# Waits of the vector engine for its own instructions, carried by the instruction instead of standing before it, in a two-layer hybrid decoder on eight cores

## The chip, the cores and the metric

The kernel runs on the 8 cores of one Trainium2 chip. Each core takes one of the 8 sequences of the batch with all weights and shares nothing with the others, so all cores run the same program at the same time. A core has TensorE (PE in the rows; its weight loads are PEld), the vector engine (DVE), ScalarE (ACT), GpSimd (POOL), which here only starts weight transfers, and SyncE (SP). The metric is the device time in microseconds of the slowest core; less is better.

## The reference

Two layers, each on a sequence of 2048 tokens of width 1024. Three causal mixers read one projection; then come an output projection, a gated feed-forward part with a causal convolution behind its up-projection, and a gated per-layer embedding.

```python
def layer(x, p, ...):
    z = rmsnorm(x) @ w_in                          # 1024 -> 3072
    # A: conv of width 4, RG-LRU (a linear recurrence), times gelu(gate), head norm
    u = causal_dwconv(a_u, rg_conv_w) + rg_conv_b
    h = scan(a, beta * ig * u);  y_a = head_rmsnorm(h * gelu(a_gate))
    # B: HGRN2, chunks of 64 tokens with a carried state S, head norm, times silu(g)
    S_new = exp(G_last) * S + einsum(k * exp(G_last - G), v)
    # C: short gated convolution of width 3
    y_c = head_rmsnorm(c_b * causal_dwconv(c_c * c_v, sc_conv_w))
    x = x + concat(y_a, y_b, y_c) @ w_out
    g, u = split(causal_dwconv(rmsnorm(x) @ w_up, conv_w))   # 1024 -> 2 * 2816, width 3
    x = x + (silu(g) * u) @ w_down
    x = x + sigmoid(x @ w_gate) * (p @ w_proj)
```

## The kernel before

Channels lie on the 128 partitions, tokens along the free dimension, 512 tokens to a tile: 4 tiles a layer, 8 in all (`NTL`). Each tile has a mixer stage M and a feed-forward stage F. The order is written out by hand (`schedule()`): the M stage of a tile runs between the pieces of the F stage of the tile before it, on every engine in the same order. The first M stage has no F beside it, and the last F stage has no M beside it. Every engine works through its own queue in order; engines wait for each other, and for themselves, by semaphores.

In a steady tile the up-projection (22 groups j of 256 columns, each two halves of 8 matmuls) runs between the 24 column groups of the mixer's input projection, two or three groups j in a step; the down-projection runs between the steps of the mixer's chain. PSUM has three banks for M (`accM`), two for F (`accF`) and three for the HGRN2 output.

For every half of a group j, ScalarE copies the up-projection from PSUM to `pre` (L501 is its helper), with two tokens carried over in `fcar`. The vector engine then makes the convolution of width 3 in three instructions: a multiplication for the first tap (TENSOR_SCALAR, L775) and two multiply-adds (SCALAR_TENSOR_TENSOR, L771), each of which reads what the one before has written (`cv`). ScalarE takes silu of the first half, and the vector engine multiplies the halves into `a_buf` (L768). All of these buffers but `a_buf` and `fcar` are parts of `sb_fbuf`.

The vector engine does not wait by itself until its last result is written, so the program has it wait: `step` counts finished instructions in the semaphore `s_own["dve"]`, and `e.wait_ge(s_own["dve"], own)` is an instruction of its own in the queue that waits for that count:

```python
step(ts(c_[:], p_[:, 2:TT + 2], pc(l, "ffn_cw", 88 + ci), None, ALU.mult))
e.wait_ge(s_own["dve"], own)
step(stt(c_[:], p_[:, 1:TT + 1], pc(l, "ffn_cw", 44 + ci), c_[:], ALU.mult, ALU.add))
e.wait_ge(s_own["dve"], own)
stt(c_[:], p_[:, 0:TT], pc(l, "ffn_cw", ci), c_[:], ALU.mult, ALU.add).then_inc(s_cv, 1)
```

The same pattern is in the RG-LRU convolution (`rg_conv`, four taps in `rU`, followed by a cumulative scan for HGRN2, L862), in the short convolution (`sc_conv`, `sb_tmF`), before the copy of the last HGRN2 state into `Sst` (L911) and behind the RG-LRU scan (L922), where the last column is copied into `hst` (L926) and the result is multiplied by the gate. Where an instruction waits both for its own engine and for another, two separate waits stand before it.

Of the kernel before, what the change touches and what calls it, by code (L numbers as in the profile page):

```python
# [9 lines left out]
ALU = mybir.AluOpType  # L10
# [87 lines left out]
def _build():  # L98
# [69 lines left out]
    def flat(w):  # L168
        return w.rearrange("p c t -> p (c t)")
# [587 lines left out]
    def dve_program():  # L757
# [42 lines left out]
        def stage_m(t):  # L800
# [35 lines left out]
            def rg_conv(c):  # L836
                u = blk(rU, c)
                e.wait_ge(s_ev, ev(t, c))
                step(ts(u, au[:, c, 3:TT + 3], pc(l, "rg_cw", 9 + c), pc(l, "rg_cb", c), ALU.mult, ALU.add))
                for tap in (2, 1, 0):  # L840
                    e.wait_ge(s_own["dve"], own)
                    i_ = stt(u, au[:, c, tap:tap + TT], pc(l, "rg_cw", 3 * tap + c), u, ALU.mult, ALU.add)
                    step(i_) if tap > 0 else i_.then_inc(s_rgu, 1)

            def sc_conv(c):
# [3 lines left out]
                for tap in (1, 0):  # L849
                    e.wait_ge(s_own["dve"], own)  # L850
                    step(stt(u[:], ccv[:, c, tap:tap + TT], pc(l, "sc_cw", 2 * tap + c), u[:], ALU.mult, ALU.add))
                e.wait_ge(s_own["dve"], own)
# [46 lines left out]
            for c in range(3):  # L899
# [3 lines left out]
                for ch in range(8):  # L903
                    before = Sst[:, c, :] if ch == 0 else states[:, 64 * ch - 64:64 * ch]
                    if ch > 0:
# [3 lines left out]
                             ALU.mult, ALU.add))  # L909
                e.wait_ge(s_own["dve"], own)  # L910
                step(e.tensor_copy(out=Sst[:, c, :], in_=states[:, 448:512]))  # L911
                e.tensor_copy(out=Sbf[:, c, 1:8, :],
# [11 lines left out]
            yield  # L924
            e.wait_ge(s_own["dve"], own)
            step(e.tensor_copy(out=hst[:], in_=rU[:].rearrange("p (c t) -> p c t", c=3)[:, :, TT - 1]))  # L926
            e.wait_ge(s_own["dve"], own)
            tt(rU[:], rU[:], flat(gg[:]), ALU.mult).then_inc(s_rgh, 1)
            e.wait_ge(s_scr, 3 * t + 3)
# [21 lines left out]
        def stage_f(t):  # L951
# [19 lines left out]
            for j in range(FC):  # L971
                for half in range(2):
# [7 lines left out]
                    step(ts(c_[:], p_[:, 2:TT + 2], pc(l, "ffn_cw", 88 + ci), None, ALU.mult))  # L980
                    e.wait_ge(s_own["dve"], own)
                    step(stt(c_[:], p_[:, 1:TT + 1], pc(l, "ffn_cw", 44 + ci), c_[:], ALU.mult, ALU.add))
                    e.wait_ge(s_own["dve"], own)
                    stt(c_[:], p_[:, 0:TT], pc(l, "ffn_cw", ci), c_[:], ALU.mult, ALU.add).then_inc(s_cv, 1)
                e.wait_ge(s_sil, FC * t + j + 1)
# [192 lines left out]
```

## Time and profile before

| | |
|---|---|
| time, median of 3 runs (lowest to highest) | 2196.05 us (2195.89 to 2201.59) |
| profiled execution, slowest core (7) | span 2259.3 us, granted TensorE clock 0.877 |
| profiled execution, core 0 | span 2193.7 us, granted clock 0.913 |
| core 0: TensorE busy | 1732.6 us, 79% |
| core 0: vector engine busy | 1410.2 us, 64%, 2367 instructions |
| core 0: ScalarE busy | 1072.9 us, 49% |

The span is from the first to the last instruction of a core. The profiled execution's own time is that of its slowest core. In it, cores 6 and 7 had a lower granted clock than the six others, so core 0 is the one that is read. Waits are not counted as instructions nor as busy time. A released engine's row ends with the idle time before it and who ended it.

### The profile page before, as it was taken

What the parts mean: (1) busy time and instruction counts of PE and PEld (TensorE: products, weight loads), DVE (VectorE), ACT (ScalarE), POOL (GpSimd) and SP (SyncE); (2) the same over time, 40 slices, a digit from 0 to 9 for tenths busy, and PEclk for the clock granted to TensorE, in tenths of its full rate; (3) what the DMA queues carried; (4) which work ended last, traced back from release to release, by engine and by line L of the source; (5) the groups of instructions that cost most, each with busy time, mean ns of one, the idle gap of its engine ahead of it and who ended that gap; (6) DMA issues with size and microseconds to landing.
All of it is one profiled execution on the core that took longest, in us unless ns stands there. A gap on an engine that the chain in (4) does not pass through costs nothing.

```text
span 2259.3 us, 32477 instructions; the slowest of 8 cores (2188.3 to 2259.3 us)
## 1 busy us (share of the span) xinstructions
PE 1828.4 (81%) x9008; PEld 791.7 (35%) x9008; DVE 1412.4 (63%) x2367; ACT 1078.8 (48%) x2176; POOL 257.7 (11%) x486
## 2 busy tenths in 40 slices
PE   2657977899778997779977799688977799687885
PEld 0322433334333343324433244233433244232331
DVE  1364786356863668646775477756786477757825
ACT  2545655255453555435553365445645365444514
POOL 0100110111110111101111011111111011010110
PEclk9858998778987789877898899899989999898996
DMA  8715974657656675557755588376955688474684
GB/s 214 109 21 83 149 115 74 109 101 125 102 87 103 105 130 90 95 97 118 131 84 90 93 146 140 65 129 98 150 94 87 113 135 144 71 131 84 109 132 150
DMA packets 80064, 248.55 MB, mean 110 GB/s; under 512 B 8464, under 2 KB 11152, under 8 KB 79888
## 3 DMA queue, kind: packets, MB, share of 16 engines
q0 software_dynamic: 70432, 229.01, 62.0%
q1 hardware_dynamic: 9456, 17.44, 2.6%
q8 instruction: 79, 1.29, 0.2%
q14 instruction: 97, 0.79, 0.1%
HBM read 467.02 MB, written 8.39 MB: 210 GB/s over the span
## 4 chain that ended last, share of the span: by engine, by line
PE 62%; DVE 20%; issue 8%; ACT 7%; DMA 2%; DVEq 1%; SPq 0%; ACTq 0%; POOLq 0%
PE ps_accF L275 38%; PE ps_accM L275 23%; DVE sb_fbuf L771 6%; ACT sb_fbuf L501 2%; DVE sb_hyF L771 2%; DVE sb_rU L771 2%; DVE sb_tmF L768 2%; DVE sb_fbuf L862 1%; DVE sb_rU L922 1%; ACT L501 1%; DVE sb_rI L768 1%; DMA sb_wbf<-w 1%; ACT sb_tqM L501 1%; DMA sb_x_res<-x 1%; DVE sb_fbuf L775 1%
## 5 line engine op out<-in xcount | busy, mean ns | idle before, releaser
L275 PE MATMUL ps_accF<-sb_hyF,sb_wbf 128*128 128x512 bf16 x3328 | 801.3, 402 | 67.6 <-DVE sb_hyF L771 39.8
L771 DVE SCALAR_TENSOR_TENSOR sb_fbuf<-sb_fbuf,sb_par 128x512 bf16<-128x512 bf16 x704 | 529.2, 752 | 75.5 <-DVE sb_fbuf L771 1.8
L275 PEld LDWEIGHTS ps_accF<-sb_hyF,sb_wbf 128*128 128x128 bf16 x3328 | 337.1, 102 | 517.8 <-issue 255.9
L1041 POOL DMA_DIRECT2D sb_wbf<-w x472 | 250.7, 533 | 1931.0 <-PE ps_accF L275 1341.5
L275 PE MATMUL ps_accM<-sb_hyM,sb_wbf 128*128 128x512 bf16 x1856 | 456.7, 406 | 17.4 <-DVE sb_hyM L771 16.3
L275 PE MATMUL ps_accF<-sb_a_buf,sb_wbf 128*128 128x512 bf16 x1408 | 357.7, 410 | 11.6 <-DVE sb_a_buf L768 5.9
L501 ACT ACTIVATE sb_fbuf<-ps_accF 128x512 bf16<-128x512 f32 x352 | 207.8, 590 | 239.7 <-PE ps_accF L275 239.2
L275 PEld LDWEIGHTS ps_accM<-sb_hyM,sb_wbf 128*128 128x128 bf16 x1856 | 190.9, 103 | 269.2 <-issue 120.5
L775 DVE TENSOR_SCALAR sb_fbuf<-sb_fbuf,sb_par 128x512 bf16<-128x512 bf16 x352 | 123.1, 350 | 162.6 <-ACT sb_fbuf L501 161.1
L275 PEld LDWEIGHTS ps_accF<-sb_a_buf,sb_wbf 128*128 128x128 bf16 x1408 | 143.4, 104 | 201.2 <-issue 71.9
L501 ACT ACTIVATE sb_fbuf<-sb_fbuf 128x512 bf16<-128x512 bf16 (+1 forms) x192 | 131.1, 683 | 151.7 <-DVE sb_fbuf L771 149.9
L501 ACT ACT_TABLE_LOAD x83 | 106.5, 1283 | 59.4 <-PE ps_accF L275 29.7
L501 ACT ACTIVATE sb_tqM<-sb_x_res 128x512 bf16<-128x512 f32 x96 | 55.0, 620 | 122.4 <-PE ps_accM L275 105.7
L768 DVE TENSOR_TENSOR sb_tmF<-sb_a_buf,ps_accF 128x512 f32<-128x512 bf16 x64 | 43.6, 681 | 96.0 <-PE ps_accF L275 72.9
L275 PE MATMUL ps_accM<-sb_hyM,sb_wgt 128*128 128x512 bf16 x48 | 19.5, 461 | 97.2 <-ACT sb_rA L501 72.1
L501 ACT ACTIVATE sb_fcar<-sb_fbuf 128x2 bf16<-128x2 bf16 x352 | 71.6, 203 | 52.6 <-ACT sb_fbuf L501 1.3
L771 DVE SCALAR_TENSOR_TENSOR sb_hyF<-sb_x_res,sb_par,sb_tmF 128x512 bf16<-128x512 f32 x64 | 43.1, 746 | 85.2 <-ACT sb_tmF L501 85.2
L768 DVE TENSOR_TENSOR sb_x_res<-sb_x_res,ps_accF 128x512 f32<-128x512 f32 x64 | 43.6, 681 | 80.1 <-PE ps_accF L275 80.1
L275 PE MATMUL ps_accM<-sb_tqM,sb_onesD 128*128 128x512 bf16 x96 | 44.7, 494 | 58.4 <-ACT sb_tqM L501 56.3
L768 DVE TENSOR_TENSOR sb_x_res<-sb_x_res,ps_accM 128x512 f32<-128x512 f32 x64 | 44.0, 688 | 75.8 <-PE ps_accM L275 75.8
L768 DVE TENSOR_TENSOR sb_a_buf<-sb_fbuf 128x512 bf16<-128x512 bf16 x176 | 75.1, 426 | 22.9 <-ACT sb_fbuf L501 6.1
L771 DVE SCALAR_TENSOR_TENSOR sb_hyM<-sb_x_res,sb_par,sb_rA 128x512 bf16<-128x512 f32 x64 | 43.1, 746 | 62.5 <-ACT sb_rA L501 62.5
(105 smaller groups left out, 1394.9 us busy)
## 6 DMA issues: line engine op xcount, KB each, us to landing
sb_wbf<-w POOLq DMA_DIRECT2D x344, 512.0 KB, 6.0
sb_wbf<-w POOLq DMA_DIRECT2D x128, 352.0 KB, 5.0
out<-sb_x_res SPq DMA_DIRECT2D x32, 256.0 KB, 3.5
sb_x_res<-x SPq DMA_DIRECT2D x3, 2048.0 KB, 16.5
sb_x_res<-x SPq DMA_DIRECT2D x8, 256.0 KB, 23.6
sb_pT<-p POOLq DMA_DIRECT2D x8, 256.0 KB, 11.4
sb_wgt<-w_gates POOLq DMA_DIRECT2D x2, 192.0 KB, 6.4
sb_smask<-cst SPq DMA_DIRECT2D x1, 256.0 KB, 3.5
```

The costliest lines, as they stand in the source:

```text
L275: return e.matmul(out, lhsT, rhs, start=start, stop=stop, skip_group_check=skip)
L501: return e.activation(out=out, in_=in_, func=func, **kw)
L768: return e.tensor_tensor(out=out, in0=in0, in1=in1, op=op)
L771: return e.scalar_tensor_tensor(out=out, in0=in0, scalar=scalar, in1=in1, op0=op0, op1=op1)
L775: return e.tensor_scalar(out=out, in0=in0, scalar1=s1, scalar2=None, op0=op0)
L862: e.tensor_tensor_scan(out=blk(hG, c), data0=smask[:], data1=blk(hT, c), initial=0.0, op0=ALU.mult, op1=ALU.add).then_inc(s_G, 1)
L922: step(e.tensor_tensor_scan(out=blk(rU, c), data0=blk(rC, c), data1=blk(rI, c), initial=hst[:, c:c + 1], op0=ALU.mult, op1=ALU.add))
L1041: e.dma_start(out=wbf[sl][:, 0:n], in_=src).then_inc(s_wld[sl], 16)
```

## The change

In five places, the separate wait for the vector engine's own count is taken out of the queue, and the instruction behind it carries the same wait for the same value (`._wait_ge`). The places are the later taps of the three convolutions, the copy of the last state, and the two instructions behind the RG-LRU scan. Which instructions run, on what data and in which order stays as it was on every engine. Own waits elsewhere, and all waits for other engines, remain separate instructions; so do the own waits between the HGRN2 state updates.

```diff
 # rg_conv
                 for tap in (2, 1, 0):
-                    e.wait_ge(s_own["dve"], own)
-                    i_ = stt(u, au[:, c, tap:tap + TT], pc(l, "rg_cw", 3 * tap + c), u, ALU.mult, ALU.add)
+                    i_ = stt(u, au[:, c, tap:tap + TT], pc(l, "rg_cw", 3 * tap + c), u, ALU.mult, ALU.add)._wait_ge(s_own["dve"], own)
                     step(i_) if tap > 0 else i_.then_inc(s_rgu, 1)
 # sc_conv
                 for tap in (1, 0):
-                    e.wait_ge(s_own["dve"], own)
-                    step(stt(u[:], ccv[:, c, tap:tap + TT], pc(l, "sc_cw", 2 * tap + c), u[:], ALU.mult, ALU.add))
+                    step(stt(u[:], ccv[:, c, tap:tap + TT], pc(l, "sc_cw", 2 * tap + c), u[:], ALU.mult, ALU.add)._wait_ge(s_own["dve"], own))
 # state of HGRN2
-                e.wait_ge(s_own["dve"], own)
-                step(e.tensor_copy(out=Sst[:, c, :], in_=states[:, 448:512]))
+                step(e.tensor_copy(out=Sst[:, c, :], in_=states[:, 448:512])._wait_ge(s_own["dve"], own))
 # behind the RG-LRU scan
-            e.wait_ge(s_own["dve"], own)
-            step(e.tensor_copy(out=hst[:], in_=rU[:].rearrange("p (c t) -> p c t", c=3)[:, :, TT - 1]))
-            e.wait_ge(s_own["dve"], own)
-            tt(rU[:], rU[:], flat(gg[:]), ALU.mult).then_inc(s_rgh, 1)
+            step(e.tensor_copy(out=hst[:], in_=rU[:].rearrange("p (c t) -> p c t", c=3)[:, :, TT - 1])._wait_ge(s_own["dve"], own))
+            tt(rU[:], rU[:], flat(gg[:]), ALU.mult)._wait_ge(s_own["dve"], own).then_inc(s_rgh, 1)
 # feed-forward convolution
                     step(ts(c_[:], p_[:, 2:TT + 2], pc(l, "ffn_cw", 88 + ci), None, ALU.mult))
-                    e.wait_ge(s_own["dve"], own)
-                    step(stt(c_[:], p_[:, 1:TT + 1], pc(l, "ffn_cw", 44 + ci), c_[:], ALU.mult, ALU.add))
-                    e.wait_ge(s_own["dve"], own)
-                    stt(c_[:], p_[:, 0:TT], pc(l, "ffn_cw", ci), c_[:], ALU.mult, ALU.add).then_inc(s_cv, 1)
+                    step(stt(c_[:], p_[:, 1:TT + 1], pc(l, "ffn_cw", 44 + ci), c_[:], ALU.mult, ALU.add)._wait_ge(s_own["dve"], own))
+                    stt(c_[:], p_[:, 0:TT], pc(l, "ffn_cw", ci), c_[:], ALU.mult, ALU.add)._wait_ge(s_own["dve"], own).then_inc(s_cv, 1)
```

## Rows read from the trace of the kernel before

**Rows 1.** List of cores: span, granted TensorE clock.
```profile
core 0: 2193.7 us, clock 0.913
...
core 7: 2259.3 us, clock 0.877
```

**Rows 2.** Page of core 0: busy us; costliest groups (count, busy us, mean ns, idle before).
```profile
PE 1732.6 (79%) x8842; PEld 770.4 (35%) x9008; DVE 1410.2 (64%) x2367; ACT 1072.9 (49%) x2176; POOL 257.5 (12%) x486
...
L771 DVE SCALAR_TENSOR_TENSOR sb_fbuf<-sb_fbuf,sb_par 128x512 bf16<-128x512 bf16 x704 | 529.0, 751 | 75.5 <-DVE sb_fbuf L771 1.8
```

**Rows 3.** Chain of waits, core 0, 1262 us: start, length; DVEq is a separate wait.
```profile
1262.20 0.37 DVE sb_fbuf L775
1262.57 0.03 issue
1262.60 0.02 DVEq L981
...
1262.66 0.76 DVE sb_fbuf L771
```

**Rows 4.** Timeline, vector engine, core 0, last feed-forward stage: start, length, instruction.
```profile
2001.82 0.35 DVE L775 TENSOR_SCALAR sb_fbuf<-sb_fbuf,sb_par 128x512 bf16<-128x512 bf16 x1
2002.27 1.61 DVE L771 SCALAR_TENSOR_TENSOR sb_fbuf<-sb_fbuf,sb_par 128x512 bf16<-128x512 bf16 x2
2003.80 0.35 DVE L775 TENSOR_SCALAR sb_fbuf<-sb_fbuf,sb_par 128x512 bf16<-128x512 bf16 x1
...
2006.30 0.35 DVE L775 TENSOR_SCALAR sb_fbuf<-sb_fbuf,sb_par 128x512 bf16<-128x512 bf16 x1
```

**Rows 5.** Waits of the vector engine, core 0: us in total, times, longest.
```profile
DVE sb_hyM L768 <- DVE sb_hyF L771: 4.1, 24, 0.2
```

**Rows 6.** Timeline, vector engine, core 0, a steady tile; idle time before in brackets.
```profile
1262.20 0.35 DVE L775 TENSOR_SCALAR sb_fbuf<-sb_fbuf,sb_par 128x512 bf16<-128x512 bf16 x1 [1.59 <-ACT sb_fbuf L501]
...
1273.17 0.35 DVE L775 TENSOR_SCALAR sb_fbuf<-sb_fbuf,sb_par 128x512 bf16<-128x512 bf16 x1 [1.91 <-ACT sb_fbuf L501]
...
1332.74 0.35 DVE L775 TENSOR_SCALAR sb_fbuf<-sb_fbuf,sb_par 128x512 bf16<-128x512 bf16 x1 [1.66 <-ACT sb_fbuf L501]
...
1410.01 1.76 DVE L768 TENSOR_TENSOR sb_rU<-sb_rU,sb_gg 128x1536 f32<-128x1536 f32 x1
```

**Rows 7.** Timeline, ScalarE, core 0, the same tile.
```profile
1268.90 0.63 ACT L501 ACTIVATE sb_fbuf<-sb_fbuf 128x512 bf16<-128x512 bf16 x1 [1.62 <-DVE sb_fbuf L771]
```

**Rows 8.** Timeline, TensorE, core 0, the same tile.
```profile
1278.01 3.61 PE L275 MATMUL ps_accF<-sb_hyF,sb_wbf 128*128 128x512 bf16 x15 [1.26 <-ACT sb_fbuf L501]
...
1364.02 0.58 PE L275 MATMUL ps_accM<-sb_hyM,sb_wgt 128*128 128x512 bf16 x1 [9.06 <-ACT sb_rA L501]
...
1397.14 0.59 PE L275 MATMUL ps_accM<-sb_tqM,sb_cbf 128*128 128x512 bf16 x1 [3.99 <-DVE sb_Sbf L912]
...
1413.60 1.44 PE L275 MATMUL ps_accM<-sb_gg,sb_cbf 128*128 128x512 bf16 x3 [6.24 <-ACT sb_gg L501]
```

**Rows 9.** Stretches, core 0: length, each engine's busy us, clock, DMA share, GB/s.
```profile
1997.33:2087.27 89.94, 71.71 (x314) 29.85 (x319) 79.41 (x140) 44.38 (x135) 10.05 (x19) 1.00 0.72 109
1332.74:1358.73 25.99, 18.47 (x81) 7.83 (x81) 23.49 (x37) 12.01 (x27) 3.69 (x7) 0.95 0.66 99
1262.20:1277.29 15.09, 14.50 (x66) 6.27 (x65) 11.64 (x20) 10.65 (x26) 2.11 (x4) 1.00 1.03 151
```

**Rows 10.** Timeline, TensorE, core 0, first tile.
```profile
116.22 1.44 PE L275 MATMUL ps_accM<-sb_cbf,sb_hyM 128*128 128x128 bf16 x12 [3.35 <-DVE sb_hyM L768]
```

**Rows 11.** Timeline, TensorE, core 0, last feed-forward stage; 20 rows repeat this pattern.
```profile
2009.86 3.61 PE L275 MATMUL ps_accF<-sb_hyF,sb_wbf 128*128 128x512 bf16 x16 [0.87 <-ACT sb_fbuf L501]
```

**Rows 12.** Chain of waits, core 0, longest pieces: start, length, count.
```profile
1220.54 5.40 DVE sb_hyF L771 x8
...
1476.27 5.40 DVE sb_hyF L771 x8
```

## The prediction

> **What bounds the kernel now.** I read the list of cores first. Cores 6 and 7 had a lower TensorE clock in the profiled execution, and core 7, whose page is printed, took 2259.3 us; core 0, at 0.913, took 2193.7 us [rows 1]. The median of the runs shown is 2196.05 us, 2.35 us over core 0's span. So every row below is core 0's, the sum is made against its 2193.7 us, and the gain is then taken off the median.
>
> The busy line says TensorE 79%, the vector engine 64% [rows 2]. Neither share says what an own wait costs; that depends on the stage, so I read in turn the chain of waits, the timelines of the vector engine, ScalarE and TensorE, and a table of stretches. The picture is this. While up-projection and the mixer's input projection are interleaved, TensorE is nearly always busy and the vector engine has time to spare. Where the vector engine falls behind, TensorE stands idle and every nanosecond between two of its dependent instructions is on the path. Those places come below.
>
> **What the change removes.** No arithmetic, no DMA, no order. 848 separate waits leave the vector engine's queue: per tile 88 in the feed-forward convolution (two before the two later taps, two halves, 22 column groups: the 704 instructions of [rows 2]), 9 in the RG-LRU convolution, 4 in the short convolution, 3 before the state copy, 2 behind the RG-LRU scan, times 8 tiles. Each wait now rides on the instruction behind it. Nothing new is queued behind a waiting instruction: the separate wait stopped the same queue at the same place.
>
> **The price of one.** The chain of waits shows one link whole [rows 3]. The first tap ends at 1262.57; the wait is recorded 0.03 us later and lasts 0.02; 0.04 later the second tap starts, at 1262.66. So a link costs 0.09 here, 0.10 by starts and durations in [rows 4] (first tap 2001.82 plus 0.35, second at 2002.27): about 0.035 until the semaphore is seen, 0.065 for the wait instruction and for bringing the next one forward. Two separate waits in a row leave more: before the mixer's gated product stand an own wait and a satisfied wait, and the idle time there is 4.1 us over 24, 0.17 each [rows 5]. So a separate wait costs 0.07 us even when it is satisfied.
>
> The trace holds no instruction that carries its wait, so the price has two ends. Upper: the whole 0.07 goes and the gap falls from 0.10 to about 0.03, as soon as the semaphore is seen. Lower: nothing goes. I suppose that a carrying instruction stands ready in the queue when its semaphore comes, so that the recorded 0.02 of the wait goes, and most of the 0.04 behind it; releasing it must take something, for which there is no row. I allow 0.02 for that and take a saving of **0.05 us a link**, nearer the upper end because the row of two waits shows the price of such an instruction directly. The Trainium skill (Perfetto Trace Analysis, Per-engine timelines) likewise draws an instruction of this engine as decoded before it waits; no row here shows it, as none carries a wait.
>
> The Trainium skill (VectorE: DVE Perf Modes, the section on the DRAIN you can't avoid) says that a chain of dependent copies with a semaphore after each took the same time as one with a semaphore after the last only, so that the semaphore costs nothing extra; by that rule the sum would be zero. The trace does not bear it out for a separate wait: a dependent second tap starts 0.10 us after the first one ends, while the first tap of the other half, which need not wait for it, starts 0.08 us before its predecessor ends (2003.80 against 2002.27 plus 1.61) [rows 4].
>
> **How many links are on the path.** Four places in each steady tile (read in the tile from 1220 to 1476 us), and the last feed-forward stage.
> - First, the step with three up-projection groups. The vector engine gets its input late at 1262.20 and works without a pause; ScalarE, whose silu of the second group waits for the vector engine, starts it at 1268.90 (six links), loads a table, evicts, and hands on at 1273.17; two links later the next silu may start, and the evictions behind it let TensorE go on at 1278.01 after 1.26 us of idleness [rows 6 to 8]. 8 links; 8 times 0.07 is 0.56, less than the 1.26 idle, so all of it counts.
> - Second, the end of the up-projection and the RG-LRU convolution. From 1332.74 [rows 6] to the end of the last cumulative scan at 1358.73 the vector engine works through. Three groups are 12 links, three convolutions 9: 21. It is busy for 23.49 of the 25.99 us [rows 9], and the 2.50 left are accounted for: 21 links and the 3 gated products, at 0.10 each, make 2.4. So nothing else is waited for on the way. TensorE stands 9.06 us before 1364.02 for the gates that come after this [rows 8].
> - Third, the states: one link before the copy of each of three blocks; TensorE waits 3.99 us, until 1397.14, for the cast behind the last. 3 links [rows 8].
> - Fourth, the RG-LRU output: the state's copy and the product at 1410.01; TensorE waits 6.24 us, until 1413.60, for ScalarE's square of that product. 2 links [rows 6, 8].
>
> That is 34 a tile. The short convolution's four do not count in a steady tile: TensorE has down-projection matmuls to do meanwhile. Seven tiles have all four places: 238. The first tile has no feed-forward stage beside it: 9, 3 and 2, and 2 of the short convolution, since TensorE there stands 3.35 us, until 116.22, for a product behind it [rows 10]: 16.
>
> The last feed-forward stage has no mixer beside it, and there the vector engine's throughput sets the time although the chain of waits, followed backwards, walks through TensorE. One group takes 4.48 us (2001.82 to 2006.30) [rows 4], in which TensorE works 3.61 and stands 0.87, waiting for ScalarE, which waits for the vector engine [rows 11]. From 1997.33 to 2087.27 that repeats 20 times, at full clock and with DMA engines 72% busy [rows 9]. Four links a group are 80 links; a group would shorten by at most 4 times 0.07 = 0.28, well within the 0.87.
>
> Sum: 238 + 16 + 80 = **334 of the 848 links**; the other 514 are hidden behind TensorE's matmuls in the interleaved phase, and would bring 514 times 0.05 = 25.7 us more if that cover were gone. 334 times 0.05 is 16.7 us: core 0's span goes to 2177.0, the median to **2179.3 us**. Late next is in each place the same chain, a little earlier; in the interleaved phase TensorE.
>
> **Rivals.**
> - *The whole price goes.* 334 times 0.07 = 23.4 us: 2172.7. For it: the two-wait row. Against: releasing a queued instruction for nothing.
> - *Others take over.* In the three-group step the DMA engines' busy share is 1.03 [rows 9], so that weights may come late when TensorE asks sooner; and in the last stage ScalarE, in the same loop, may hold the pace. Without the 56 links of the first place and half of the 80, 238 links are left: 11.9 us, 2184.2. Against: TensorE waits there for ScalarE, not for weights, in every row read.
> - *Nothing happens.* The carried wait is treated at the queue's head just like a separate one, the link stays at 0.10, and the time at 2196. The 0.07 of a satisfied wait speaks against it. It is what would have to hold here for the Trainium skill's rule on the DRAIN (VectorE: DVE Perf Modes) to decide.
> - *Slower.* The release of an instruction that carries its wait takes longer than the separate wait did. It is decided at the same 334 links: at a gap of 0.12 the kernel is 6.6 us slower (0.3%, about what a measurement of this kernel can tell from no change), and at the 0.17 of two waits 23.4 us, 2219. Nothing in the trace speaks for it but the lack of any carried wait to read.
>
> **Chances and range.** The forecast (2176 to 2185, a link 0.033 to 0.06 cheaper) 0.45; the whole price (2170 to 2176) 0.20; others take over (up to 2190) 0.15; nothing 0.14; slower 0.06. The first three are faster by over 0.3%: 0.80. Leaving out 0.20, nothing and slower, gives a range of 2170 to 2192.
>
> **What will show it.** A second tap should start about 0.05 us after the first one ends instead of 0.10; the group of the last feed-forward stage should take 4.28 us instead of 4.48, with TensorE idle 0.67 instead of 0.87; the distance of two normalisations of the feed-forward input (1220.54 to 1476.27, 255.7 us [rows 12]) should fall by 34 times 0.05 = 1.7, to 254.0. The gaps with two separate waits, of which none is folded, should stay at 0.17. If the link stays at 0.10, the price was wrong; if it shrinks and the tile does not, the count of links was; a new wait of TensorE for weights in the interleaved phase would mean the second rival.

## The result, and the profile after

The changed kernel takes **2167.66 us** (median, 2166.14 to 2168.50), the kernel before 2195.97 beside it: a ratio of 0.9869, 95% interval 0.9851 to 0.9886. It is 28.3 us faster, by 1.3%. The forecast was 2179.3, the range 2170 to 2192: the direction was right, the gain 11.6 us larger than forecast and the time just outside the range. Some executions have a lower granted clock on one half of the chip, whatever the kernel: the ratios here and below, and on one chip the medians of cores 0 to 3, which alone are compared there, are formed from the others, all other medians from all.

The list of cores, span and granted clock of each (compare [rows 1]):
```profile
core 0: 2164.7 us, clock 0.919
core 1: 2154.0 us, clock 0.922
core 2: 2165.1 us, clock 0.919
```
The page's busy line and its group of the two later taps (core 2, the slowest, whose page is printed; compare [rows 2]; count, busy us, mean ns, idle before):
```profile
PE 1741.0 (80%) x9008; PEld 770.3 (36%) x9008; DVE 1410.8 (65%) x2367; ACT 1074.4 (50%) x2176; POOL 258.2 (12%) x486
...
L771 DVE SCALAR_TENSOR_TENSOR sb_fbuf<-sb_fbuf,sb_par 128x512 bf16<-128x512 bf16 x704 | 529.2, 752 | 24.9
```
The 704 taps take 752 ns, before on core 0 751: the instructions themselves are what they were. The idle time in front of them fell from 75.5 to 24.9 us, by 50.6, or 0.072 each. The chain of waits shows one link, first tap to second, without the separate wait of [rows 3] (core 0; start, length):
```profile
1254.32 0.37 DVE sb_fbuf L775
1254.68 0.03 issue
1254.71 0.76 DVE sb_fbuf L771
```
What is left between two dependent instructions is the 0.03 that before passed until the wait was recorded. From instruction to instruction the gap is 0.035 (24.9 us over 704 taps) instead of 0.104 (two taps of 0.752 in 1.61 us [rows 4]): a link costs **0.069 us** less, the whole price of the separate wait. The waits of the vector engine show that the places with two separate waits, which nobody touched, stay at 0.17 [rows 5]:
```profile
DVE sb_hyM L768 <- DVE sb_hyF L771: 4.2, 24, 0.2
```
In the last feed-forward stage, the vector engine and then TensorE (core 0; start, length, idle time before in brackets):
```profile
1983.36 0.35 DVE L775 TENSOR_SCALAR sb_fbuf<-sb_fbuf,sb_par 128x512 bf16<-128x512 bf16 x1
1983.74 1.54 DVE L771 SCALAR_TENSOR_TENSOR sb_fbuf<-sb_fbuf,sb_par 128x512 bf16<-128x512 bf16 x2
1985.19 0.35 DVE L775 TENSOR_SCALAR sb_fbuf<-sb_fbuf,sb_par 128x512 bf16<-128x512 bf16 x1
...
1987.57 0.35 DVE L775 TENSOR_SCALAR sb_fbuf<-sb_fbuf,sb_par 128x512 bf16<-128x512 bf16 x1
```
```profile
1986.78 3.40 PE L275 MATMUL ps_accF<-sb_hyF,sb_wbf 128*128 128x512 bf16 x15 [0.60 <-ACT sb_fbuf L501]
```
A group takes 4.21 us (1983.36 to 1987.57) where it took 4.48 [rows 4]: four links of 0.069, not of 0.05. TensorE stands 0.60 a group, not 0.87 [rows 11].

TensorE in a steady tile of core 0, at the places that the prediction named (compare [rows 8]):
```profile
1269.58 3.61 PE L275 MATMUL ps_accF<-sb_hyF,sb_wbf 128*128 128x512 bf16 x15 [0.88 <-ACT sb_fbuf L501]
...
1354.15 0.58 PE L275 MATMUL ps_accM<-sb_hyM,sb_wgt 128*128 128x512 bf16 x1 [8.85 <-ACT sb_rA L501]
...
1386.53 0.58 PE L275 MATMUL ps_accM<-sb_tqM,sb_cbf 128*128 128x512 bf16 x1 [3.92 <-DVE sb_Sbf L909]
1402.61 1.44 PE L275 MATMUL ps_accM<-sb_gg,sb_cbf 128*128 128x512 bf16 x3 [6.10 <-ACT sb_gg L501]
```
The same four waits end, each shorter: 1.26 to 0.88, 9.06 to 8.85, 3.99 to 3.92, 6.24 to 6.10. No new wait has taken their place. The two normalisations of the feed-forward input, from which a steady tile is measured (chain of waits; compare [rows 12]):
```profile
1212.63 5.40 DVE sb_hyF L771 x8
...
1465.20 5.40 DVE sb_hyF L771 x8
```
252.57 us apart, where they were 255.73: 3.2 us a tile, not the 1.7 forecast, and more than the 34 links of the tile are worth at the full price (34 x 0.069 = 2.3). One tile is a small sample: from the first tap of a tile to that of the next, the first six tiles of core 0 take 255.6 to 256.6 us before and 252.2 to 253.7 after, but for one of 258.3. Still, more than the links has been gained, and the table of stretches shows what. The same matmuls behind the gates' wait, before and then after (core 0; start and end, length, busy us of TensorE and its weight loads, the vector engine, ScalarE, GpSimd, granted clock, DMA share, GB/s):
```profile
1364.02:1378.92 14.90, 14.85 (x82) 6.54 (x83) 10.73 (x16) 8.82 (x14) 1.20 (x3) 0.81 0.32 47
```
```profile
1354.15:1368.45 14.30, 14.24 (x82) 6.40 (x83) 10.60 (x15) 8.83 (x14) 1.21 (x3) 0.84 0.29 52
```
82 matmuls take 14.24 us instead of 14.85. TensorE works nearly without a pause in both stretches; what differs is the clock granted after its pause of 9 us, 0.84 in the mean instead of 0.81 (of the two levels, it is more of the stretch at 2.4 GHz and less at 1.2). And over the whole program, core 1, before and after:
```profile
0.00:2300.00 2300.00, 1751.12 (x9008) 771.39 (x9008) 1410.45 (x2367) 1073.59 (x2176) 257.57 (x486) 0.92 0.70 108
```
```profile
0.00:2300.00 2300.00, 1730.82 (x9008) 768.04 (x9008) 1410.38 (x2367) 1074.62 (x2176) 258.43 (x486) 0.93 0.64 108
```
The same 9008 matmuls take 20.3 us less on that core. So the span has to be read in two parts: the time in which TensorE works, and the rest, its pauses. As a mean over the cores of which all 9008 matmuls are recorded (cores 1 to 5 before, 1 to 5 and 7 after), the matmuls' time went from 1748.1 to 1736.7 (**-11.4 us**), the pauses from 443.1 to 422.8 (**-20.4**). A link cannot shorten a matmul, so what the links give is looked for in the pauses: 20.4 us would be 296 links of 0.069.

The two parts are not quite independent. In the profiled execution of the kernel before, core 7 was granted 0.877, and its matmuls took 80.3 us longer than the mean of cores 1 to 5, its pauses 12.2 us less (1828.4 and 430.9): other engines go on while TensorE works more slowly. By this one comparison some seventh of any extra matmul time comes off the pauses, which is an estimate.

### The profile page after: what moved, and what is told of

The parts are those of the page before. It is cut to its first block, busy times and chain, and to the rows that moved or that the text cites. A ratio compares the mean times of both kernels' runs of the same rounds, so it can differ in the third digit from the quotient of the medians.

```text
span 2165.1 us, 31629 instructions; the slowest of 8 cores (2154.0 to 2165.1 us)
## 1 busy us (share of the span) xinstructions
PE 1741.0 (80%) x9008; PEld 770.3 (36%) x9008; DVE 1410.8 (65%) x2367; ACT 1074.4 (50%) x2176; POOL 258.2 (12%) x486
## 4 chain that ended last, share of the span: by engine, by line
PE 59%; DVE 22%; issue 8%; ACT 7%; DMA 2%; DVEq 1%; SPq 0%; ACTq 0%; POOLq 0%
PE ps_accF L275 36%; PE ps_accM L275 23%; DVE sb_fbuf L771 7%; DVE sb_hyF L771 2%; DVE sb_rU L771 2%; ACT sb_fbuf L501 2%; DVE sb_tmF L768 2%; DVE sb_fbuf L775 1%; ACT L501 1%; DVE sb_fbuf L860 1%; DVE sb_rU L919 1%; DVE sb_rI L768 1%; DMA sb_x_res<-x 1%; ACT sb_tqM L501 1%; DMA sb_wbf<-w 1%
## 5 line engine op out<-in xcount | busy, mean ns | idle before, releaser
L275 PE MATMUL ps_accF<-sb_hyF,sb_wbf 128*128 128x512 bf16 x3328 | 754.5, 385 | 68.8 <-DVE sb_hyF L771 45.5
L771 DVE SCALAR_TENSOR_TENSOR sb_fbuf<-sb_fbuf,sb_par 128x512 bf16<-128x512 bf16 x704 | 529.2, 752 | 24.9
L275 PEld LDWEIGHTS ps_accF<-sb_hyF,sb_wbf 128*128 128x128 bf16 x3328 | 326.2, 99 | 483.5 <-issue 116.1
L275 PE MATMUL ps_accM<-sb_hyM,sb_wbf 128*128 128x512 bf16 x1856 | 428.1, 388 | 17.4 <-DVE sb_hyM L771 16.3
L275 PEld LDWEIGHTS ps_accM<-sb_hyM,sb_wbf 128*128 128x128 bf16 x1856 | 184.1, 100 | 247.8 <-issue 41.3
L501 ACT ACT_TABLE_LOAD x83 | 106.5, 1283 | 55.1 <-PE ps_accF L275 24.3
## 6 DMA issues: line engine op xcount, KB each, us to landing
sb_pT<-p POOLq DMA_DIRECT2D x8, 256.0 KB, 11.6
```

Source lines behind the costliest of these rows:

```text
L275: return e.matmul(out, lhsT, rhs, start=start, stop=stop, skip_group_check=skip)
L501: return e.activation(out=out, in_=in_, func=func, **kw)
L771: return e.scalar_tensor_tensor(out=out, in0=in0, scalar=scalar, in1=in1, op0=op0, op1=op1)
```

## Experiments

The table gives for each kernel how many own waits the instruction carries (of 848), its median and that of the kernel before beside it, the ratio with its 95% interval, and for the profiled execution the matmuls' time and the pauses, as above. The kernel before has one profile for all rows; on the chips of e1 to e14 the mean span of its cores, in the runs of the ratios, was 2190.4 to 2191.8 us at a granted clock of 0.914, as in cores 1 to 5 of that profile (2191.2, 0.914). The kernels with filling come later.

| kernel | carried | median, before | ratio | matmuls | pauses |
|---|---|---|---|---|---|
| before | 0 | 2195.97 | 1 | 1748.1 | 443.1 |
| changed | 848 | 2167.66, 2195.97 | 0.9869 [0.9851, 0.9886] | 1736.7 | 422.8 |
| e1, each wait twice | 0 | 2226.91, 2194.33 | 1.0147 [1.0132, 1.0162] | 1758.1 | 464.2 |
| e2, a second, earlier wait | 848 | 2163.47, 2194.33 | 0.9863 [0.9850, 0.9876] | 1735.9 | 423.1 |
| e3, last stage alone | 88 | 2187.17, 2194.33 | 0.9971 [0.9959, 0.9982] | 1747.3 | 436.4 |
| e4, other groups alone | 448 | 2194.07, 2194.33 | 1.0004 [0.9994, 1.0014] | 1752.2 | 438.0 |
| e5, six groups alone | 168 | 2194.50, 2198.12 | 0.9985 [0.9973, 0.9997] | 1754.6 | 434.6 |
| e6, mixer alone | 144 | 2196.09, 2198.12 | 0.9989 [0.9969, 1.0009] | 1758.6 | 435.3 |
| e7, all of the vector engine | all | 2156.81, 2198.12 | 0.9816 [0.9803, 0.9830] | 1754.3 | 398.5 |
| e8, and of ScalarE | all | 2154.40, 2198.12 | 0.9810 [0.9796, 0.9823] | 1758.5 | 387.1 |
| e10, without the mixer | 704 | 2188.76, 2194.78 | 0.9976 [0.9965, 0.9986] | 1762.9 | 422.1 |
| e11, without the other groups | 400 | 2180.40, 2194.78 | 0.9937 [0.9924, 0.9949] | 1749.1 | 426.8 |

**e1: every own wait twice.** The price of a link, with the sign turned.
```
+ e.wait_ge(s_own["dve"], own)
  e.wait_ge(s_own["dve"], own)
```


> The kernel before, with each of the 848 own waits standing twice in the queue, the second already satisfied when it is reached. Theory A (every separate wait instruction that stands behind the semaphore's arrival costs 0.069 us, so that the gap between dependent instructions is 0.035 plus 0.069 for each): the gap rises from 0.104 to 0.173 and the kernel is slower than before by about as much as the change made it faster, 23 to 29 us, so about 2219 to 2225. Rival B (the gain came from the queue running on ahead while an instruction waits, and a satisfied wait costs nothing): the gap stays 0.104 and the time 2196.

Measured: 32.6 us slower, beyond the 23 to 29 expected. The vector engine's timeline in the last feed-forward stage (core 0):
```profile
2014.18 0.35 DVE L780 TENSOR_SCALAR sb_fbuf<-sb_fbuf,sb_par 128x512 bf16<-128x512 bf16 x1 [4.73 <-ACT sb_fbuf L501]
2014.70 0.75 DVE L776 SCALAR_TENSOR_TENSOR sb_fbuf<-sb_fbuf,sb_par 128x512 bf16<-128x512 bf16 x1 [0.17 <-DVE sb_fbuf L780]
2015.63 0.75 DVE L776 SCALAR_TENSOR_TENSOR sb_fbuf<-sb_fbuf,sb_par 128x512 bf16<-128x512 bf16 x1 [0.17 <-DVE sb_fbuf L776]
```
0.17 between two dependent taps, where one wait leaves 0.10 and a carried one 0.035: every separate wait that the queue comes to late costs the same 0.069, whether it is the one that holds or is satisfied already. The pauses grow by 21.1 us, as much as the change shortens them; the matmuls take 10.0 us more, which the expectation had no term for.

**e2: the instruction carries its wait, and a separate wait for one count earlier stands ahead.** As many instructions in the queue as before, but that wait is met while the instruction ahead still runs.
```
+ e.wait_ge(s_own["dve"], max(own - 1, 1))
  stt(...)._wait_ge(s_own["dve"], own)
```


> The changed kernel, with a separate own wait put back before each of the 848 instructions that carry one, but for the count of one instruction earlier, so that the queue has as many wait instructions as before and the separate one is passed while the instruction ahead still runs. Theory A (a wait costs only where it stands behind the arrival of the semaphore that releases the path): the gap stays 0.035 and the time 2168. Rival C (each instruction in the queue costs its 0.069 us wherever it stands, and the change won by having 848 fewer): the gap goes back to 0.104 and the time to 2196.

Measured: 0.9863, the changed kernel's ratio within the intervals. The gap stays 0.03 (core 0, last feed-forward stage):
```profile
1980.36 0.35 DVE L779 TENSOR_SCALAR sb_fbuf<-sb_fbuf,sb_par 128x512 bf16<-128x512 bf16 x1
1980.74 1.54 DVE L775 SCALAR_TENSOR_TENSOR sb_fbuf<-sb_fbuf,sb_par 128x512 bf16<-128x512 bf16 x2
```
So it is not the number of instructions that costs. A separate wait adds nothing that can be seen when it is passed while the engine is busy, and costs 0.069 when the next instruction stands behind it.

**e3: the last feed-forward stage alone.**
```
+ if place == "ff" and t == NTL - 1:
+     return make()._wait_ge(s_own["dve"], own)
+ e.wait_ge(s_own["dve"], own)
```


> Only the 88 waits of the last feed-forward stage, which has no mixer beside it, are carried. Theory A (the vector engine's throughput sets the pace of all 22 groups): each group takes 4.20 instead of 4.48 us, TensorE's pause falls from 0.87 to 0.59, and the kernel is 5.5 to 6.1 us faster than before. Rival D (only the links on the chain of waits as printed, 22 here, count): 1.5 us. Rival E (weights for the down-projection and the per-layer gate come late behind a faster stage and give it back): under 2 us, with longer waits of TensorE for weights behind the stage.

Measured: 6.4 us by the ratio, 7.2 by the medians, with pauses 6.7 shorter; 22 groups of four links are 88 x 0.069 = 6.1. The rivals, 1.5 and under 2, are out. The prediction counted 80 of these. This stage runs at full clock [rows 9], and there the price and the count alone make the sum (the matmuls' time differs by 0.8).

**e4, e5, e6: the other parts, each alone.** With e3 they are the whole change. The condition of e3's diff becomes, in turn:
```
e4: place == "ff" and t < NTL - 1 and j not in (8, 9, 10, 19, 20, 21)
e5: place == "ff" and t < NTL - 1 and j in (8, 9, 10, 19, 20, 21)
e6: place != "ff"
```


> Only the waits of those 16 of 22 feed-forward groups in the first seven tiles are carried that the prediction called hidden behind TensorE's matmuls: 448 of the 848. Theory A as predicted: no difference, within 0.1%. Rival F (some of them were on the path, as the changed kernel's trace suggests with 0.3 to 0.4 us a tile between group 9 and group 18): 2 to 3 us faster. Rival G (all of them count at 0.069): 31 us.

> Only the waits of the six feed-forward groups 8 to 10 and 19 to 21 of the first seven tiles are carried: 168 of the 848, of which the prediction counted 20 of 24 a tile on the path. Theory A (0.069 us a link, 140 links, nothing else): 9.7 us faster. Rival H (TensorE, evictions or half-clock matmuls limit it to the 1.1 us a tile that these groups gained in the changed kernel's trace): 7.5 us. Rival I (a shorter pause of TensorE also brings matmuls back from half clock, so that the gain is larger than the links): over 11 us.

> Only the 144 waits of the mixer are carried (RG-LRU convolution, short convolution, last state, behind the RG-LRU scan), none of the feed-forward part. Theory A (0.069 us for each of the 114 links counted, 14 a tile and two of the first): 7.9 us faster. Rival J (only the strictly serial stretch of the RG-LRU convolution counts, 9 a tile): 5.0 us. Rival K (all 144 count, and half-clock matmuls come back with a shorter idle time): 10 us or more.

Measured: 0.3, 3.6 and 2.0 us faster by the medians; the intervals of e4 and e6 include 1. For e5 and e6 no expectation held, and e4's "no difference" holds for the time but not for the pauses. With e3 it is some 12 us; the whole gives 28. The table says where it went: each of the three shortens the pauses (by 5.1, 8.5 and 7.8 us) and lengthens the matmuls' time (by 4.1, 6.5 and 10.5; e6's profiled execution was 3.3 us longer than the mean of its runs, so some 7 is the better estimate there). With e3 the pauses of the parts add up to 28.1 us, more than the 20.4 of the whole; the matmuls' time to +20.3 instead of -11.4. It is the clock, not the pauses, by which the whole is more than its parts. One correction to the parts: by the timeline of [rows 6] the first place works on groups 6 and 7 and the first half of 8, so six of its eight links lie in e4 and only two in e5. Counted links are then 42 in e4, 98 in e5, 114 in e6 and 80 in e3.

**e7, e8: every wait ahead of an instruction of the vector engine is carried by it (the last of them, where there are several), then those of ScalarE too.** Here waits for other engines are folded as well.
```
- def dve_program():   e = nc.vector
+ def dve_program():   e = Carry(nc.vector)   # keeps waits back, hands the last to the next instruction
```


> Every instruction of the vector engine carries the last of the waits that stand before it, own or of another engine; only where several stand, the earlier ones stay separate. Theory A (0.069 us for each wait behind which the path goes on): beyond the changed kernel the 21 state updates a tile on the path (168, 11.6 us), the 22 gated products of the last feed-forward stage and three a tile of the others (3 us), and the waits for other engines on the path (some 10 a tile, 5 us): 2145 to 2152 in the level where the kernel before takes 2195. The gap between two state updates falls from 0.104 to 0.035 and that behind two waits from 0.173 to 0.104. Rival L (only own waits are cheaper when carried, since a wait for another engine is released by a late semaphore anyway): 2155.

> As the run with every last wait of the vector engine carried, and ScalarE's last waits carried too. Theory A (a separate wait of ScalarE costs about what two of them stand apart in its chain, 0.06 us, wherever the path goes through it): some 40 such places a tile, 15 to 20 us less than with the vector engine alone, so 2125 to 2137. Rival M (ScalarE's waits are mostly hidden, as its idle time is spent waiting for others): within 5 us of the run with the vector engine alone.

Measured: 41 and 44 us faster. The pauses fall by 44.6 and 56.0, more than the time: the matmuls take 6.2 and 10.4 us longer. e7 misses its 2145 to 2152 and lies near the rival's 2155, but not for the rival's reason: its pauses are 24.3 us shorter than the changed kernel's, where the expected terms make 20, and its matmuls take 17.6 us more. e8 is 2.4 us below e7, as its rival expected (within 5) and not 15 to 20; ScalarE's waits still shorten the pauses by 11.4.

**e10 and e11: the whole change without one part.** Two theories for the missing additivity: the pauses add up and the clock does not, or two chains end in the same waits.
```
e10: place == "ff"
e11: not (place == "ff" and t < NTL - 1 and j not in (8, 9, 10, 19, 20, 21))
```


> All 704 waits of the feed-forward taps are carried, the 144 of the mixer are separate again. The four parts of the change, each done alone, gave 6.4, 0, 3.3 and 2.4 us, 12 in all, and the whole gives 28. Theory N (pauses and clock): a link shortens TensorE's pauses by its 0.069 us wherever DVE is waited for, and that part adds up; what does not add up is the time that TensorE's matmuls take, since the clock granted to them falls or does not fall by how its pauses lie. On the cores of which all matmuls are recorded the pauses went from 443.1 to 422.8 us with the whole change (-20.4), and with the parts alone by -6.7, -5.1, -8.5 and -7.8; the matmuls' own time went from 1748.1 to 1736.7 with the whole, and by -0.8, +4.1, +6.5 and +10.5 with the parts. N expects here: pauses shorter by 12 to 20 us, matmuls' time anywhere between -12 and +10, and the span as their sum. Theory O (chains that meet): two chains end in the same wait, a part alone moves the wait to the other chain, and the clock follows and is no cause. O expects the pauses to lose most of the gain without the mixer (less than 10 us shorter), the matmuls' time within 4 us of before.

> All carried but the 448 taps of the feed-forward groups 0 to 7 and 11 to 18 of the tiles beside a mixer, which the prediction held to be hidden: 400 are carried, among them every link that it counted. Theory P (the count was right): 334 counted links and the 8 more of the last stage are worth 342 x 0.069 = 23.6 us at most, and the pauses shrink as in the whole change, by 18 to 22 us. Theory O (chains that meet): the 448 matter once the others are gone, and the pauses shrink by less than 14 us. Theory N (pauses and clock) takes P's pauses and lets the matmuls' time differ by up to 20 us from that of the whole change, so the time may lie anywhere from 2166 to 2190 us with the same pauses.

Measured for e10: 6.0 us faster, with pauses 21.1 us shorter, as short as in the whole change. The chains that meet expected less than 10. So by the pauses the mixer's links look worthless once the others are gone (alone they gave 7.8); but some 4 us of these short pauses may come from the slower matmuls (a seventh of 26.2, an estimate), so how little they are worth is not settled. The matmuls take 14.8 us more than before, 26.2 more than in the changed kernel, past the +10 that the clock's theory allowed; and that pauses add up, as it held, fails too (28.1 alone, 20.4 together; with the seventh for the clock put back, some 25 and 22). Stretches of core 1 behind the states' wait, 53 matmuls, before, after and e10:
```profile
1397.06:1407.28 10.22, 10.21 (x53) 4.19 (x53) 5.49 (x5) 5.54 (x8) 1.05 (x2) 0.84 0.39 53
```
```profile
1376.85:1386.85 10.00, 9.99 (x53) 4.13 (x53) 5.49 (x5) 5.55 (x8) 1.06 (x2) 0.86 0.41 68
```
```profile
1395.38:1406.66 11.28, 11.28 (x53) 4.51 (x53) 5.62 (x5) 5.54 (x8) 1.06 (x2) 0.75 0.30 42
...
0.00:2300.00 2300.00, 1763.04 (x9008) 775.73 (x9008) 1410.39 (x2367) 1075.93 (x2176) 258.52 (x486) 0.91 0.65 108
```
The same 53 matmuls, busy without a gap: 10.21, 9.99 and 11.28 us, at a granted clock of 0.84, 0.86 and 0.75. The pause ahead of them hardly differs (3.67, 3.60 and 3.75 us); what differs is how much of the stretch runs at the lower of the two levels. So two kernels with equal pauses are 21 us apart. Why the same pause costs more in one kernel than in the other no run shows.

The Trainium skill (TensorE: Matmul & The Clock Gate, HAM oscillation — how this bites in real kernels) describes how a pause costs clock: a TensorE that waits between bursts of matmuls is set back to half clock, starts the next burst slow, and pays for it again in every tile. The trace agrees, with the 0.75 to 0.86 of these stretches behind each pause.

e11 measured 14.4 us faster and pauses 16.3 us shorter, between what the two theories expected (18 to 22, under 14). Its expectation was wrong in that every counted link is carried: six of the eight of the first place are not, 42 in all, worth 2.9 of the missing 4 us; the rest is open. This kernel also shows that the clock's part comes in steps: on core 1, from first tap to first tap, the first six tiles of this one execution take 257.6, 254.2, 257.6, 254.0, 252.6 and 252.8 us, with the same instructions and the same waits carried.

**e13 and e14: hold the clock up in both kernels.** If the clock is the rest, it must vanish when TensorE does not pause. Matmuls of constants that nobody reads are put ahead of four waits in each tile; they are added work and leave the outputs alone.
```
+ def busy(out, n):
+     for _ in range(n):
+         mm(out[:, 0:384], onesD[:], cbf[:], True, True)
...
+ busy(pst, 45)                     # third gate
  e.wait_ge(s_u16, 3 * t + c + 1)
```


> The kernel before, with matmuls of constants that nobody reads (384 columns each, into a bank that the next matmul overwrites) put ahead of four waits of TensorE in each tile: 45 ahead of the gate of the third channel block (a pause of 9.06 us), 18 ahead of the short convolution's squares (3.99), 30 ahead of the RG-LRU's squares (6.24), 24 ahead of the first feed-forward group (5.36). At 0.16 us each they leave 1 to 2 us of each pause. Theory N (pauses and clock): the pauses are what the clock falls after; filled, the stretches behind them run at 1.00, and the kernel gets faster by 20 to 60 us though it does more work. Theory O (the clock is no cause of the time): nothing to gain, within 5 us of before or slower.

> The changed kernel with the same idle-time matmuls at the same four places. Theory N (pauses and clock): with the clock held up in both, the change is worth its links alone, about 296 x 0.069 = 20 us: this kernel is 17 to 23 us below the kernel before with the same filling, not the 28 to 32 us that the two show without it. Theory O (chains that meet, no clock): 28 to 32 us apart, as without filling.

Measured: e13 1.0057 [1.0045, 1.0069], 12 us slower than before, not 20 to 60 faster; e14 0.9941 [0.9928, 0.9954]. The first filling was misplaced: the wait for a bank stood ahead of it, so its 45 matmuls lay on the path. TensorE of e13 at that place (core 1):
```profile
1363.63 0.38 PE L275 MATMUL ps_accM<-sb_hyM,sb_wgt 128*128 128x512 bf16 x1 [0.90 <-ACT sb_hyM L514]
1373.28 0.58 PE L275 MATMUL ps_accM<-sb_hyM,sb_wgt 128*128 128x512 bf16 x1 [9.27 <-ACT sb_rA L514]
1373.66 4.90 PE L275 MATMUL ps_accF<-sb_a_buf,sb_wbf 128*128 128x512 bf16 x11
```
The pause is still 9.27 us, and the 45 come behind it (from 1378.35), some 7.5 us in each of 8 tiles, 60 us. The 936 added matmuls take some 155 us at 0.166 each (an estimate from e15's rows below), so that e13's own take 1857.6 - 155 = 1703, 45 less than in the kernel before, at a granted clock of 0.948 instead of 0.914: 60 - 45 comes near the 12 us that were lost. The number was that of the theory without the clock, the account that of the clock.

As a pair the two still answer: 25.8 us apart by their medians, between the 17 to 23 and the 28 to 32 of the two theories. The profile takes it apart: matmuls 1857.6 and 1856.3, pauses 343.8 and 321.4. Where the clock's part is nearly gone (-1.3 us), the change shortens the pauses by 22.4 and the span of these cores by 23.7.

**e15, e16, e17, e12: the filling put right.** These and e18, e19 ran on the chip of which only cores 0 to 3 are compared, and are set beside the kernel before there. Ahead of the 46 stands a wait for the bank's last reader.
```
+ if c == 1 and gi == 1:
+     if t > 0:
+         e.wait_ge(s_y, 8 * (t - 1) + 3)
+     busy(po[0], 46)               # a bank that is idle there
  pst = bank_m(s_gate, 6 * t + 2 * c + gi + 1)
```


> The kernel before with idle-time matmuls again, the first filling put right. In the run before, the 45 ahead of the third gate stood behind the wait for a bank, which was the real wait of that pause (9.27 us, for ScalarE's read of the bank that the second channel block's second gate gets), and so they lay on the path: some 45 x 0.16 = 7 us in each of 8 tiles, 57 us, against 12 us that the kernel lost in all. Now 46 of them go into a bank that is idle there, ahead of that wait, and the others are 12, 32 and 20. Theory N (pauses and clock): matmuls behind the pauses run at 1.00; 2207 - 57 = 2150 us, plus or minus 15. Theory O (the clock is no cause of the time): 2185 to 2200 us.

> The changed kernel with the same filling. Theory N (pauses and clock): below the kernel before with this filling by its links alone, 17 to 25 us, with the matmuls' own time within 3 us of that kernel's (with the first filling the two were 25 us apart, 1 us of it the matmuls' own time). Theory O: 28 to 32 us apart.

> The last of the waits ahead of every instruction of VectorE, ScalarE and TensorE carried by it, with the same filling. All waits of VectorE carried gave 41 us without the filling, of VectorE and ScalarE 42, in both with matmuls that took 6 to 10 us longer than before. Theory N (pauses and clock): with the clock held up the gains of links and of the filling add up, some 40 to 60 us below the kernel before with this filling. If carried waits of TensorE change nothing and the clock is no cause: about 2150 us, as without filling.

> All carried but the 168 taps of groups 8 to 10 and 19 to 21 of the tiles beside a mixer (places 1 and 2 of the prediction): 680 are carried. The prediction's count puts 8 + 12 links of a tile there on the path, 140 in all. Theory P (the count was right): TensorE's pauses shrink by 20.4 - 140 x 0.069 = 11 us, not by 20. Theory Q (what was counted there is recovered from other groups of the same chain): by 16 us or more. The matmuls' own time may differ by up to 20 us from that of the whole change in either, so the time may lie between 2165 and 2200 us.

Mean of cores 0 to 3, median of the runs: the kernel before 2217.9 us, e15 2153.6, e16 2135.9, e17 2093.1, e12 2198.8. TensorE of e15 at the place of the 9 us pause, and its whole program (core 1):
```profile
1324.65 0.38 PE L275 MATMUL ps_accM<-sb_hyM,sb_wgt 128*128 128x512 bf16 x1 [0.89 <-ACT sb_hyM L516]
1324.87 7.64 PE L275 MATMUL ps_po<-sb_cbf,sb_onesD 128*128 128x384 bf16 x46
1334.09 0.38 PE L275 MATMUL ps_accM<-sb_hyM,sb_wgt 128*128 128x512 bf16 x1 [1.58 <-ACT sb_rA L516]
```
```profile
0.00:2300.00 2300.00, 1852.28 (x9888) 844.86 (x9888) 1409.95 (x2367) 1073.23 (x2176) 257.57 (x486) 0.96 0.65 108
```
With 880 matmuls more the kernel before is 64 us faster on these cores, inside the 2150 plus or minus 15 expected. 46 of them take 7.64 us, all 880 some 146 (an estimate): without them the kernel's own matmuls take 1852.3 - 146 = 1706 us on this core, 45 less than the 1751.1 of the kernel before in its profile from another chip. On this chip the granted clock of cores 0 to 3 rose from 0.901 to 0.956. The pauses that are left (2148.1 - 1852.3 = 296) and the filling (146) make 442, as long as the pauses were (2193.4 - 1751.1 = 442): the filling is hidden, and the gain is the clock. With e13, which shows the same 45 us on a chip with 0.914 before, that settles that the matmuls' time lies on the path and that filled pauses bring it down. It does not make the length of the pauses a measure of it, as e10 shows.

e16 is 17.7 us below e15, inside the 17 to 25 expected; its pauses are 21.2 us shorter (276.8 beside 298.0, cores 1 to 3) as in the other pairs. In its profile the matmuls take 13 us more, where at most 3 were expected, but that execution was the longest of its 11 on these cores (2145.1 us, median 2135.9), so that in a usual one it would be 3 to 4 us (21.2 less 17.7), an estimate; why its clock varies stays open. e17 carries the waits of three engines and fills the pauses: 125 us below the kernel before on these cores, and 61 below e15, where 40 to 60 were expected. e12 leaves out the groups of the second place and two links of the first, 98 counted links a kernel and not 140. It is 19 us faster than the kernel before there. Its pauses are 418.0 us on cores 1 to 3, 25.1 below the 443.1 of the other chip; some 6 may come from its slower matmuls (1792.7, 44.6 more; an estimate), which leaves 19, nearer to the 16 or more by which other links replace these than to the 11 of the count (14 with 98 links). There is no trace of the kernel before on that chip, so it is not settled.

**e18 and e19: e15 and e17 again.**

> The kernel before with the second filling, on another chip, since the runs of the first time have no undisturbed partner. There the kernel before had cores 0 to 3 at 2218 us and this one at 2154. Theory N (pauses and clock): 2130 to 2160 us beside 2194, TensorE's pauses at 295 to 305 us (298 on cores 1 to 3 of the first time), and matmuls whose own time comes down by some 40 us but for the 880 added ones. Theory O (the clock is no cause of the time): 2185 to 2200 us.

> All waits of the three engines carried, with the second filling, on another chip; cores 0 to 3 stood at 2093 us the first time. Theory N (pauses and clock): 2070 to 2100 us beside 2194, pauses at about 232 us as the first time. If the first time's gain came from that chip: above 2130 us.

The same chip came up. Cores 0 to 3: the kernel before 2213.7, e18 2154.5, e19 2089.0, pauses 298 and 232 us on cores 1 to 3: as the first time. What the corrected filling gives on another chip was not measured; the first one (e13) is the nearest, with 45 us less for the matmuls.

## Why the prediction fell short

**The price of a link was mis-sized.** This step took 0.05 us, since "releasing it must take something, for which there is no row", and allowed 0.02 for that. Releasing costs nothing that can be seen: the gap is 0.035 and the saving 0.069, the upper of its two bounds. The row of two waits [rows 5] had shown the price; the allowance had no row at all. On 334 links that is 6.3 us. The pauses of e1 confirm the price in the other direction, e3 in a stage at full clock.

**The count of 334 links was about right in sum, partly by luck.** At 0.069 they would be 23.0 us; the pauses shrank by 20.4, or 296 links, and by 21.2 and 22.4 in the two filled pairs. In the single places: the last stage holds 88 links, not 80; groups that had been called hidden gave 0.3 us a tile between groups 9 and 18 (45.4 to 45.1); alone, the parts e3 to e6 shortened the pauses by 6.7, 5.1, 8.5 and 7.8, where their counted links make 5.5, 2.9, 6.8 and 7.9; and the mixer's bring less when the others are gone (e10). So links were missed, and links that count alone do not add up with the rest, which the sum took for granted; the two nearly cancel. Together the links gave 20.4 us where 16.7 were forecast.

**The sum had no term for TensorE's clock.** It took the matmuls' time as given. They took 11.4 us less, the larger part of what was missed: 3.7 + 11.4 = 15.1 us in the profiled cores' mean (31.8 instead of 16.7), 11.6 in the medians. The rows could have raised it: the pauses of [rows 8] stand ahead of matmuls whose granted clock the trace of the kernel before has (0.81 behind the gates' wait, above). They could not have sized it: with parts of the change the matmuls take from 1 us less to 15 more, with the whole 11 less, and no rule that these runs show says beforehand which. A fair range would have reached some 15 us to both sides for it.

**The rivals.** "The whole price goes" was right on the price, and its 2172.7 still 5.0 us too high for want of the clock. "Others take over" did not show: no wait for weights replaced the four. "Nothing happens" and "Slower" are refuted by the gap of 0.035. The Trainium skill's rule on the DRAIN (VectorE: DVE Perf Modes, The DRAIN you can't avoid), by which a semaphore after each copy of a chain costs nothing extra, agrees with e2, where the separate wait is passed early; where the next instruction stands behind the separate wait, the runs measure 0.069, and the measurement decides.

## What to carry to other kernels

Price a separate wait by the gap that two of them leave, and take all of it for the gain unless a row shows what the release costs; count it only where TensorE, or whatever sets the end, waits for that engine. Then read the span as matmul time and pauses: a change that moves pauses can also move the granted clock, here by up to 15 us either way, and parts that seem worthless alone may have paid for their links in slower matmuls. Where TensorE must wait some microseconds in every tile, matmuls of constants into an idle bank, ahead of the wait that really holds it, may be worth more than the waits; here it was shown on one chip.

## What the runs showed that was not expected

- A wait costs by when the queue reaches it: 0.069 us for each separate wait that stands in front of a dependent instruction when the one ahead ends, satisfied or not; nothing that can be seen when it is passed while the engine works; and 0.035 from the end of an instruction to the start of one that carries its wait.
- Two kernels with the same pauses (e10 and the changed one, 422.1 and 422.8 us) are 21 us apart: the same matmuls take 26.2 us longer, at a granted clock of 0.911 instead of 0.920. The cause of that difference is open.
- 880 useless matmuls made the kernel before 59 to 64 us faster on cores 0 to 3 of the chip on which it was measured, where the granted clock rose from 0.90 to 0.956.
